# Weight columns in the order of use, later selection and gathers, and small identity products in TensorE's waits

## The diff under test

The host now orders the 512 q columns of `w_in` as the two q units use them, so that each unit is loaded by one transfer in place of four. TensorE multiplies the identity by itself, 128 x 128, a given number of times in front of certain waits: at the first unit (6), at the layer change (9 and 9), and around the router's logits, ranks and dispatch (4, 3, 2, 7 and 4). In the first layer VectorE copies kv with a lookahead of one unit less. At the layer change ScalarE takes the four feature blocks in the order 0, 2, 1, 3. In the first expert VectorE builds the last round's selection after the `w_lo` of all units ahead of the next rows' transposes, and GpSimd gathers the results only when the last loads of the eighth expert may go out.

```diff
--- before.py
+++ after.py
@@ -197,6 +197,8 @@
             p.before[(l, "ffn")] = len(p.units)
             for i in range(4):
                 p.step(("xT", 1, 0, i), rounded=True)
+            a, b = (("xT", 1, 0, i) for i in (1, 2))
+            p.rounded[a], p.rounded[b] = p.rounded[b], p.rounded[a]
     return p
 
 
@@ -511,6 +513,8 @@
         def source(key):
             l, name = key[0], key[1]
             w_in = t["w_in"]
+            if name == "q":
+                return feature_tile(w_in, l, C_Q + 256 * key[2])
             if name == "kv":
                 return feature_tile(w_in, l, C_K)
             if name == "lr":
@@ -553,7 +557,7 @@
 
         def transfers(key):
 
-            return 4 if key[1] == "q" else 2 if key[1] == "branch" and key[3] == 0 else 1
+            return 2 if key[1] == "branch" and key[3] == 0 else 1
 
         for i, (key, _) in enumerate(dense.units):
             total[i % RAW] += 16 * transfers(key)
@@ -587,15 +591,7 @@
                         result_rows[P * (n - OVER - 2):P * (n - OVER - 1), :]
                     sp.dma_start(rows.rearrange("p (a c) -> p a c", a=2),
                                  zeros.unsqueeze(1).to_broadcast((P, 2, 512))).then_inc(rows_zeroed, 16)
-                if key[1] == "q":
-
-                    dst = raw[:, slot, :].rearrange("p (k h g d) -> p k h g d", k=KD, h=2, g=2)
-                    for g in range(2):
-                        for h in range(2):
-                            head = 4 * g + 2 * key[2] + h
-                            sp.dma_start(dst[:, :, h, g, :], feature_tile(t["w_in"], key[0], C_Q + CHUNK * head, CHUNK))\
-                              .then_inc(raw_loaded[slot], 16)
-                elif transfers(key) == 2:
+                if transfers(key) == 2:
 
                     src = source(key)
                     dst = raw[:, slot, :].rearrange("p (k n) -> p k n", k=KB)
@@ -829,6 +825,7 @@
             over = pool.value_load(ovi[0:1, 0:1], min_val=0, max_val=OVER)
             with pool.If(over > 0):
                 pool.wait_ge(y_sent, 16 * (ROUNDS - 1))
+            pool.wait_ge(lo_ready, U0 + EXPERTS * E_UNITS - E_RAW + 1)
             for k, dst in enumerate((x, y2)):
                 for i in range(TT):
                     pool.indirect_dma_start(dst[:, i, :], None, result_rows[:, :],
@@ -895,7 +892,7 @@
 
             def normalized_features(l, w, n, ahead=SPLIT):
 
-                for i in range(3 if (l, w) == (1, 2) else 4):
+                for i in (0, 2, 1, 3) if (l, w) == (1, 0) else range(3 if (l, w) == (1, 2) else 4):
                     tile, h = divmod(i, 2)
                     key = ("xT", l, w, i)
                     round_until(dense.before[key] + ahead)
@@ -1263,7 +1260,7 @@
 
             for l in range(DEPTH):
                 key = (l, "kv")
-                ready(key)
+                ready(key, ahead=SPLIT if l else SPLIT - 1)
                 dve.tensor_copy(kT[:, :], pb(key)[:, 0:T])
                 done(dve.tensor_copy(vT[:, :], pb(key)[:, T:2 * T]), key)
                 key = (l, "bk")
@@ -1641,6 +1638,7 @@
                 rest_to(plan.before[("hT", GU_STEPS - 1)] + 2)
                 hidden_rest(GU_STEPS - 1)
                 if prev is None:
+                    rest_to(plan.before["xeT"])
                     dve.wait_ge(last_ready, 1)
                     make_sel(COLS - 1)
                 rest_to(plan.before["xeT"] + 2)
@@ -1827,6 +1825,11 @@
                                             src[:, i, P * (k0 + k):P * (k0 + k) + P], ident)
                 last.then_inc(step_done, 1)
 
+            def idle_work(b, n):
+
+                for i in range(n):
+                    pe.matmul(bank[b][:, 0:P], ident, ident, start=True, stop=True)
+
             def first_features():
 
                 for i in range(4):
@@ -1834,11 +1837,13 @@
                         pe.wait_ge(x_loaded[i // 2], 16)
                     transposes(("xT", 0, 0, i), x, 2 * i)
 
-            def x_to_features(l, w, n, tile):
+            def x_to_features(l, w, n, tile, idle=0):
 
                 for h in range(2):
                     key = ("xT", l, w, 2 * tile + h)
                     begin_step(key)
+                    if h == 0:
+                        idle_work(dense.bank[key][0][0], idle)
                     pe.wait_ge(act_normed if h else dve_normed, 2 * n + tile + 1)
                     for k in range(4):
                         last = pe.transpose(pb(key)[:, P * k:P * k + P], x[:, tile, P * (4 * h + k):P * (4 * h + k) + P], ident)
@@ -1851,12 +1856,15 @@
             pe.wait_ge(bias_in, 32)
             pe.matmul(pb("bias")[0:SWA_HEADS, 0:REL], table[:, :], onehot[:, :], start=True, stop=True)\
               .then_inc(step_done, 1)
+            idle_work(dense.bank[(0, "kv")][0][0], 6)
 
             for l in range(DEPTH):
 
                 if l:
-                    for i in range(TT):
-                        x_to_features(1, 0, 2, i)
+                    x_to_features(1, 0, 2, 0)
+                    x_to_features(1, 0, 2, 1, idle=9)
+                    await_banks(pe, dense.bank[(1, "kv")])
+                    idle_work(dense.bank[(1, "kv")][0][0], 9)
 
                 def features_from(k):
                     for i in (k,) if l == 0 else (0, 2) if k == 0 else (1, 3) if k == 2 else ():
@@ -2105,14 +2113,18 @@
                                      start=(k == 0), stop=(k == KD - 1))
                 return last
 
+            idle_work(dense.bank[("xT", 1, 2, 2)][0][0], 4)
             logits(0, 0)
-            x_to_features(1, 2, 3 * DEPTH - 2, 1)
+            x_to_features(1, 2, 3 * DEPTH - 2, 1, idle=3)
+            pe.wait_ge(drained[3], route.used[3])
+            idle_work(3, 2)
             logits(0, 1)
             logits(1, 0)
             last = logits(1, 1)
             last.then_inc(step_done, 1)
             b, n = route.bank["ranks"][0]
             pe.wait_ge(drained[b], n)
+            idle_work(3, 7)
             pe.wait_ge(picked_ready, 1)
             pe.matmul(bank[b][:, 0:E], earlier, picked[:, 0, :], start=True, stop=True)
             pe.matmul(bank[b][:, E:2 * E], earlier, picked[:, 1, :], start=True, stop=False)
@@ -2120,6 +2132,7 @@
 
             for b, n in route.bank["dispatch"]:
                 pe.wait_ge(drained[b], n)
+            idle_work(3, 4)
             pe.wait_ge(sel_ready, 1)
             pe.wait_ge(x_gained, TT)
             for k in range(KD):
@@ -2265,6 +2278,11 @@
     nc = bacc.Bacc("TRN2", target_bir_lowering=False, num_devices=1)
     arrays = {name: np.ascontiguousarray(inputs[name]) for name in _INS}
 
+
+    w_in = arrays["w_in"].copy()
+    q = w_in[:, :, C_Q:C_K].reshape(DEPTH, D, 2, 2, 2, CHUNK)
+    w_in[:, :, C_Q:C_K] = q.transpose(0, 1, 3, 4, 2, 5).reshape(DEPTH, D, C_K)
+    arrays["w_in"] = w_in
     arrays["conv_w"] = np.ascontiguousarray(arrays["conv_w"].reshape(DEPTH, 3, KB, P).transpose(3, 0, 1, 2))
     arrays["b_merge"] = np.ascontiguousarray(arrays["b_merge"].reshape(DEPTH, 3 * KD, P).transpose(2, 0, 1))
     arrays["ln_f"] = np.ascontiguousarray(np.stack([
```

## The program it belongs to

```python
def hybrid_mixer(x, w_in, b_merge, sink, pos_bias, w_alpha2, b_alpha2, gla_gain, conv_w, w_branch, w_out):
    B, S, _ = x.shape
    (aq, ak, av, bq, bk, bv, br, blr, cb, cc, ch, gate) = jnp.split(x @ w_in, IN_OFFSETS, axis=-1)
    y_a = swa_sink_attention(aq.reshape(B, S, SWA_HEADS, HEAD_DIM),
                             ak.reshape(B, S, SWA_KV_HEADS, HEAD_DIM),
                             av.reshape(B, S, SWA_KV_HEADS, HEAD_DIM), sink, pos_bias)
    ...
    merged = gates[:, :, 0] * (y_a @ w_branch[0])
    merged = merged + gates[:, :, 1] * (y_b @ w_branch[1])
    merged = merged + gates[:, :, 2] * (y_c @ w_branch[2])
    return merged @ w_out

def swiglu(x, w_gu, w_d):
    g, u = jnp.split(x @ w_gu, 2, axis=-1)
    return (jax.nn.silu(g) * u) @ w_d

def moe_swiglu(x, w_router, b_router, w_gu, w_d):
    ...
    logits = (xt @ w_router).astype(jnp.float32) + b_router.astype(jnp.float32)
    top_logit, top_e = lax.top_k(logits, TOP_K)
    top_w = jax.nn.softmax(top_logit, axis=-1)
    ...
    def expert_block(args):
        xe, e = args
        g, u = jnp.split(xe @ w_gu[e], 2, axis=-1)
        return (jax.nn.silu(g) * u) @ w_d[e]

    yb = lax.map(expert_block, (xb, blk_e)).reshape(n_rows, D)
    out = jnp.zeros_like(xt).at[row_tok].add(yb * row_w[:, None])
    return out.reshape(B, S, D)

def reference(...):
    for l in range(DEPTH):
        h = hybrid_mixer(x, w_in[l], ...)
        x = layer_norm(alpha * x + h, ln1_g[l], ln1_b[l])
        h = cross_attention(x, mem, w_xq[l], w_xkv[l], w_xo[l])
        x = layer_norm(alpha * x + h, ln2_g[l], ln2_b[l])
        if l % 2 == 0:
            h = swiglu(x, w_ff_gu[l // 2], w_ff_d[l // 2])
        else:
            h = moe_swiglu(x, w_router[l // 2], b_router[l // 2], w_e_gu[l // 2], w_e_d[l // 2])
        x = layer_norm(alpha * x + h, ln3_g[l], ln3_b[l])
    return x
```

## Where the time went without the edit

| | |
|---|---|
| median of 3 runs | 1901.09 us (1900.62 to 1902.73) |
| profiled execution: time, span | 1902.15 us, 1900.3 us |
| TensorE busy | 1855.1 us, 98% of the span |
| VectorE, ScalarE, GpSimd busy | 1435.0, 1133.4, 113.5 us |
| chain that ended last, by engine | TensorE 88%, GpSimd 4%, VectorE 3%, DMA 1% |
| DMA | 532.90 MB, mean 280 GB/s |

### One profiled run, no edit

One profiled execution on the slowest core, in us unless ns is written; L12 is line 12 of the kernel. 1 busy time (PEld: TensorE's weight loads), 2 busy tenths in 40 slices (PEclk: granted clock), 3 DMA queues, 4 the chain that ended last, 5 costly groups with the idle time before them and its releaser, 6 DMA issues.

```text
span 1900.3 us, 27313 instructions
## 1 busy us (share of the span) xinstructions
PE 1855.1 (98%) x10612; PEld 1630.2 (86%) x10612; DVE 1435.0 (76%) x1118; ACT 1133.4 (60%) x938; POOL 113.5 (6%) x140
## 2 busy tenths in 40 slices
PE   7999999999989999999899999999999999999996
PEld 6899999899979899998787888888888888888785
DVE  4695566665456765674798898988989889898888
ACT  3534454543344544453677777777777777777774
POOL 3000000000000000000393000000000000000200
PEclk8999999999999999999899999999999999999998
DMA  9857664466545465554599999999999999999993
GB/s 255 261 184 220 223 218 165 151 204 200 187 135 191 148 193 185 199 178 133 187 379 396 380 387 370 390 375 385 386 366 390 368 385 391 365 390 369 387 398 144
DMA packets 289427, 532.90 MB, mean 280 GB/s; under 512 B 25784, under 2 KB 110184, under 8 KB 289344
## 3 DMA queue, kind: packets, MB, share of 16 engines
q1 hardware_dynamic: 282432, 509.64, 75.4%
q0 software_dynamic: 4352, 14.02, 2.3%
q10 hardware_dynamic: 2560, 8.06, 1.1%
HBM read 516.09 MB, written 15.60 MB: 280 GB/s over the span
## 4 chain that ended last, share of the span: by engine, by line
PE 88%; POOL 4%; DVE 3%; DMA 1%; issue 1%; ACT 1%; SPq 1%; PEld 0%; PEldq 0%; DVEq 0%; ACTq 0%; POOLq 0%
PE bank L1725 27%; PE bank L1727 27%; PE bank L1726 27%; PE bank L2170 1%; DMA raw_more<-w_e_gu 1%; PE bank L2023 1%; DVE w_lo L1549 1%; PE bank L1998 1%; DMA raw<-w_in 1%; POOL slot_rows L822 0%; POOL ovf L742 0%; SPq L596 0%; PE bank L1886 0%; PE bank L2203 0%; PE bank L1932 0%
## 5 line engine op out<-in xcount | busy, mean ns | idle before, releaser
L1549 DVE TENSOR_TENSOR w_lo<-raw,w_hi 128x2048 fp32r<-128x2048 f32 x288 | 652.2, 2289 | 81.0 <-ACT w_hi L1066 80.8
L1066 ACT ACTIVATE w_hi<-raw 128x2048 fp32r<-128x2048 f32 x288 | 550.8, 1917 | 84.6 <-PE bank L1727 82.7
L1173 DVE TENSOR_TENSOR w_lo<-raw,w_hi 128x2048 fp32r<-128x2048 f32 x140 | 318.4, 2276 | 281.9 <-ACT w_hi L863 281.0
L863 ACT ACTIVATE w_hi<-raw 128x2048 fp32r<-128x2048 f32 x140 | 266.3, 1905 | 427.9 <-PE bank L1727 405.9
L1725 PE MATMUL bank<-w_hi,xe_hi 128*128 128x512 f32 x896 | 352.9, 394 | 3.7 <-DVE w_lo L1549 2.4
L1725 PE MATMUL bank<-xT_hi,w_hi 128*128 128x256 f32 x1200 | 345.6, 288 | 5.5 <-DVE xT_lo L1190 3.0
L1727 PE MATMUL bank<-w_hi,xe_lo 128*128 128x512 f32 x896 | 349.4, 390 | 0.0
L1726 PE MATMUL bank<-w_lo,xe_hi 128*128 128x512 f32 x896 | 348.9, 389 | 0.0
L1726 PE MATMUL bank<-xT_lo,w_hi 128*128 128x256 f32 x1200 | 342.4, 285 | 0.0
L1727 PE MATMUL bank<-xT_hi,w_lo 128*128 128x256 f32 x1200 | 342.3, 285 | 0.0
L1725 PEld LDWEIGHTS bank<-xT_hi,w_hi 128*128 128x128 f32 x1200 | 233.3, 194 | 8.7 <-issue 5.7
(11 more groups left out here) (365 smaller groups left out, 2287.3 us busy)
## 6 DMA issues: line engine op xcount, KB each, us to landing
raw<-w_e_gu SPq DMA_DIRECT2D x192, 1024.0 KB, 8.4
raw<-w_e_d SPq DMA_DIRECT2D x96, 1024.0 KB, 7.3
raw<-w_in SPq DMA_DIRECT2D x49, 1024.0 KB, 5.3
raw_more<-w_e_gu SPq DMA_DIRECT2D x32, 1024.0 KB, 8.3
raw<-w_ff_gu SPq DMA_DIRECT2D x22, 1024.0 KB, 5.1
raw<-w_xkv SPq DMA_DIRECT2D x16, 1024.0 KB, 5.3
raw_more<-w_e_d SPq DMA_DIRECT2D x16, 1024.0 KB, 6.7
raw<-w_ff_d SPq DMA_DIRECT2D x11, 1024.0 KB, 4.7
```

Of the source, the lines that this page charges most:

```text
L863: act.activation(w_hi[:, u % SPLIT, 0:f], raw[:, u % RAW, 0:f], ACT.Copy).then_inc(hi_ready, 1)
L1066: act.activation(w_hi[:, u % SPLIT, :], place, ACT.Copy).then_inc(hi_ready, 1)
L1173: dve.tensor_tensor(w_lo[:, u % SPLIT, 0:f], raw[:, u % RAW, 0:f], w_hi[:, u % SPLIT, 0:f].bitcast(F32), ALU.subtract).then_inc(lo_ready, 1)
L1549: dve.tensor_tensor(w_lo[:, u % SPLIT, :], expert_raw(i)[1], w_hi[:, u % SPLIT, :].bitcast(F32), ALU.subtract).then_inc(lo_ready, 1)
```

## Timing with the edit

New time over old: 0.991, so faster.

The changed kernel takes 1883.96 us in the median (1883.1 to 1885.02, 4 runs) against 1901.14 us before; the ratio is 0.991, 95% interval 0.9897 to 0.9922, so 17.2 us or 0.9% faster. The profiled execution spans 1882.6 us against 1900.3 us: 17.7 us to be found in the two traces.

The account below looks back on a forecast made before the run. The prediction took TensorE to bound the kernel along the dense layers and experts, nearly all its chain of waits being its own matmuls. Gains of 9, 1.5, 2.5 and 2 us sum to 15 us: 1886 us, between 1879.5 and 1892.5.

Parts of the forecast that it names:

- The first unit: At the first layer's start, early loads and smaller lookahead remove TensorE's 5.0 us wait and the lower clock: 9 us.
- The layer change: Between the layers, the other block order and small products attack waits on xT_lo and the clock behind them: 1.5 us.
- The router: In the router, small products hold the clock for matmuls that ran at 0.52: 2.5 us of up to 3.4.
- The experts: In the experts, moving selection and gathers away from the roundings gives back half of TensorE's 4.0 us w_lo wait: 2 us.
- The feared way to a slower end: Late loads keep the 5.0 us wait, the clock falls, four gathers end after the last product: some 1909 us; slower 0.02.

## Afterwards

### Why the prediction was right, and where its terms were off

The main cause: with one transfer to a q unit the loads of the first layer leave SyncE's queue some 16 us earlier, TensorE's wait of 5.0 us and the lower clock behind it go, and the first scores begin 9.0 us sooner (44.8 us in place of 53.8). That is half of the 17.7 us between the traces. The q columns alone gave 6.6 us of it; all the rest of the change with the old columns gave 3.6 us; the two overlap by 1.2 us. The rest has a remedy of its own for the wait of 5.0 us, the smaller lookahead for kv, but with the old columns waits of 3.5 us for the late weights took its place. The small products are worth 1.3 us of the 9.0 where they hold the clock at the first unit. In the three traced kernels without them the first matmuls of 256 columns stood 0.21 us apart; with them they stood 0.12 us apart in four of five, and in the fifth, for most of the first 2 us, 0.21 again.

**The first unit, forecast 9 us, measured 9.0.** The forecast took the price of a transfer from its issue, 2.8 us, saw that six fewer would free the queue, and added the lower clock behind the wait. All three are in the traces: the eight transfers held the queue for 20.6 us, 2.6 us each; the unit behind q was issued at 15.3 us and not at 31.2; TensorE was busy without a gap from 20 to 40 us, and the granted clock read 1.00 where it had read 0.67. With four transfers to a unit put back TensorE waited again, 2.4 us at the first and 1.1 us at the second q unit. One detail was loose: the forecast counted on the smaller lookahead as well. With early loads it is not needed; put back, it moved the first scores by 0.1 us. That the size came out to the tenth is chance: in an execution with only the gathers put back the first scores began at 45.9 us, and in one with the selection and the gathers put back at 44.3, though both parts lie far behind. The pieces moved more slowly too: from 10 to 20 us the DMA engines were equally busy in both kernels (shares 1.15 and 1.13), but moved 251 GB/s with q in runs of 256 bytes and 339 GB/s with runs of 1 KB. The Trainium skill, DMA: Bandwidth & Descriptors, section Specifications, names 512 bytes as the least for line rate; this trace agrees, with those two rates. The host's order changed both the number of transfers and the length of the runs, so no run here shows which of the two held the queue.

**The layer change, forecast 1.5 us, measured 2.1.** The forecast had the new order of the blocks and the small products shorten the waits for xT_lo and hold the clock behind them. Without the small products 1.6 of the 2.1 us stayed. The new order shows at the first matmul: from the second tile's transposes to it 4.4 us passed before (562.31 to 566.75 us) and 3.6 us after (553.17 to 556.77 us), and 3.65 us without the products; with the old order and the new q columns it was 4.4 us again. A second wait for xT_lo, 1.1 us, follows 2.8 us later in the changed kernel. The order was not undone alone, so the split is only read from the traces; and as the q columns alone, with neither the order nor the products, already had 0.6 us less in this stretch than the kernel before, part of the 1.6 us may be a difference between executions.

**The router, forecast 2.5 us, measured 1.5.** The step that failed is that the products would hold the clock. The logits' two last blocks did run at the full clock, in 2.0 us for 16 records, but then it fell while the products ran. Windows of the changed kernel (length; busy PE, PEld, DVE, ACT, POOL; PEclk, DMA share, GB/s):

```profile
902.00:904.00 2.00, 2.00 (x19) 2.00 (x19) 1.90 (x6) 2.00 (x2) 0.00 (x0) 1.00 0.00 0
904.00:906.00 2.00, 2.00 (x13) 2.00 (x11) 1.07 (x10) 2.00 (x2) 0.00 (x0) 0.51 0.00 0
```

From 904 us TensorE, busy with products of the identity, had half its clock, the level of 1.2 GHz. Its timeline there (start us, us, engine, line, operation, count):

```profile
901.44 1.95 PE L2112 MATMUL bank<-w_rt,xn 128*128 128x8 f32 x16 [0.56 <-ACT xn L902]
...
903.25 2.64 PE L1831 MATMUL bank<-mats 128*128 128x128 f32 x14
905.68 0.43 PE L2129 MATMUL bank<-picked,mats 128*128 128x8 f32 x2
...
906.82 2.06 PE L1831 MATMUL bank<-mats 128*128 128x128 f32 x8
908.67 4.78 PE L2141 MATMUL bank<-sel,x 128*128 128x128 f32 x32
```

Slow products end late, and the ranks behind them began 2.3 us after the logits, where before it was 1.9. In an execution of the same router with only the gathers put back, far behind it, the clock stayed up there, the ranks began 1.8 us after the logits, the dispatch took 3.8 us and the stretch 2.6 us less: the size of this term is a matter of the execution. Without any of the products the stretch took 2.6 us more than in the changed kernel, and the dispatch 6.4 us. The Trainium skill, TensorE: Matmul & The Clock Gate, Part 1: The HAM clock gate, says that how many matmuls one kernel runs at the lower clock when it starts differs from run to run. These executions show the like in the router, with 3.8 and 4.8 us for the same dispatch.

**The experts, forecast 2 us, measured 4.8 (1.8 in the first, 3.0 in the eighth).** The mechanism was right and its size off: the forecast took half of the 4.0 us that TensorE waited for w_lo, but all of it went, and the stretches gave 0.8 us more than their waits. With the selection put back VectorE stood 2.5 us for GpSimd, and 1.8 us of the first expert came back. With the gathers early again the eighth expert took 1.5 and, in another run, 1.7 us longer, not 3.0. The cause of those 1.5 to 1.7 us is shown by the loads: in the eighth expert they took 12.3 us in the median from issue to landing with the gathers early and 7.8 us with the gathers late. What gave the other 1.3 to 1.5 us is open. It shows as TensorE's waits for w_lo between the seventh and the eighth expert's transposes, 2.4 us in the kernel before and 0.8 us with the gathers put back, though the loads landed as late in both (12.1 and 12.3 us). A kernel with all else as before but the q columns had 121.6 us there as the kernel before had 121.8, so it seems to hang on some other part of the change, but these are single traces, and none of the runs names it.

**The feared way to a slower end** did not come. The forecast named late loads and four gathers that end after the last product, for 1909 us; it does not work this number out, and four gathers of 2.8 us on top of 1901 would be 1912. The gathers, issued from 1844.8 to 1852.0 us, took 0.9 to 2.4 us each and were in time, and the stretch behind the eighth expert's transposes took 34.2 us against 34.4.

The sum of 15 us against 17.2 was so near in part by luck: the router's missing 1.0 us stands against 2.8 us more in the experts and 0.6 us more at the layer change.

### What to carry to other kernels

Look at the issuing queue itself when an engine starves early: a weight that comes in many transfers of short runs can hold up every load behind it, and a reordering on the host takes that away. Put waits on a slow engine's results, and bulk transfers that nobody needs yet, behind the work that feeds the engine that sets the end. Count small filler products as a chance and not as a gain: they pay where they bridge a wait and the clock stays up, and where it falls they end late, in front of the work that they were to speed up.

### What the runs showed of the hardware that was not expected

The issue of a load has no fixed price. These are the eight transfers of q in the kernel before, 256 KB each in 1024 runs of 256 bytes, in the first layer and then in the second: the time that one held SyncE's queue (least, median and most, in ns), and the first and last start in us.

```profile
L596 SPq DMA_DIRECT2D raw<-w_in x8: 1232/2392/4219, 7.9 to 26.9; - x8
```

```profile
L596 SPq DMA_DIRECT2D raw<-w_in x8: 368/690/1345, 536.3 to 543.9; - x8
```

Nor do the bytes set it: the unit behind q, 1 MB, held the queue for 2.64 us in the first layer, and units of 1 MB in the second for 0.37 us. In the changed kernel with only the gathers early again, the load of an expert's unit right behind the gathers, at 1769.2 us, took 4.90 us to issue, where the median in that expert was 0.37. So a price read at one place of a trace holds for that place; what raises it no run here shows.

The granted clock of a window can miss a slow stretch at the start. In that same run its row for 10 to 20 us has 1.00, while TensorE's timeline shows matmuls of 256 columns 0.21 us apart, as at half clock:

```profile
10.49 2.93 PE L1830 MATMUL bank<-mats 128*128 128x128 f32 x12
...
13.43 0.41 PE L1723 MATMUL bank<-xT_lo,w_hi 128*128 128x256 f32 x1
13.65 0.41 PE L1724 MATMUL bank<-xT_hi,w_lo 128*128 128x256 f32 x1
```

In the changed kernel the same matmuls stood 0.12 us apart. The rows of the two other runs with slow matmuls there, the q columns alone and the changed kernel without the products, read 1.00 as well; the distance between matmuls is the surer sign.
